# Low parts of the projection weights on VectorE instead of GpSimd, in the prompt's attention

**Profile.** How to read it: one execution, slowest core, us unless ns; L and a number is a source line. 1 busy time by engine, 2 the same in 40 slices (tenths; PEclk the granted TensorE clock), 3 DMA queues, 4 the chain that set the end, 5 groups by cost and what they waited for, 6 DMA issues and landing times. The chain is left out here.

```text
span 2620.5 us, 51046 instructions
## 1 busy us (share of the span) xinstructions
PE 2308.7 (88%) x21174; PEld 2102.2 (80%) x21174; DVE 1187.0 (45%) x2330; ACT 790.7 (30%) x1494; POOL 441.7 (17%) x239
## 2 busy tenths in 40 slices
PE   5999999999999999999999789999246637999996
PEld 4998989898988888899999777888223327999996
DVE  4244545444454545348898144444223425443223
ACT  4343333333332332122222344544111113232111
POOL 0000000000000000001100499999200000000000
PEclk8999999999999999999999899999668877999998
DMA  3321222222221212268775513221575632342232
GB/s 116 98 83 60 83 64 75 64 79 60 80 79 60 80 62 85 75 198 287 226 254 186 153 57 93 69 85 44 164 236 170 189 115 103 124 146 106 102 101 93
DMA packets 124556, 301.65 MB, mean 115 GB/s; under 512 B 24218, under 2 KB 37156, under 8 KB 118596
## 3 DMA queue, kind: packets, MB, share of 16 engines
q1 hardware_dynamic: 97972, 242.44, 29.1%
q0 software_dynamic: 7696, 32.78, 3.6%
q10 hardware_dynamic: 18688, 23.59, 2.8%
HBM read 261.55 MB, written 45.54 MB: 117 GB/s over the span
## 5 line engine op out<-in xcount | busy, mean ns | idle before, releaser
L177 PE MATMUL acc<-xh,w_hi 128*128 128x272 f32 x3008 | 670.5, 304 | 24.0 <-DVE xl L433 12.0
L177 PE MATMUL acc<-xh,w_lo 128*128 128x272 f32 x3008 | 624.8, 289 | 0.0
L177 PE MATMUL acc<-xl,w_hi 128*128 128x272 f32 x3008 | 623.8, 289 | 0.0
L177 PEld LDWEIGHTS acc<-xh,w_hi 128*128 128x128 f32 x3008 | 472.1, 190 | 76.0 <-issue 45.4
L177 PEld LDWEIGHTS acc<-xl,w_hi 128*128 128x128 f32 x3008 | 475.7, 190 | 0.0
L177 PEld LDWEIGHTS acc<-xh,w_lo 128*128 128x128 f32 x3008 | 473.4, 190 | 0.0
L160 DVE TENSOR_TENSOR w_lo<-w_raw,w_hi 128x1024 fp32r<-128x1024 f32 x166 | 203.2, 1224 | 412.6 <-ACT w_hi L152 411.5
L152 ACT ACTIVATE w_hi<-w_raw 128x1024 fp32r<-128x1024 f32 x188 | 198.5, 1056 | 301.1 <-PE acc L177 245.7
L1171 DVE SCALAR_TENSOR_TENSOR b_C<-b_rows,b_pos_s,b_C 128x512 f32<-128x512 f32 x240 | 162.4, 743 | 0.0
L893 PE MATMUL rbank<-m 64*64 64x64 f32 x3840 | 130.9, 220 | 1.1 <-DVE m L584 1.1
L893 PEld LDWEIGHTS rbank<-m 64*64 64x64 f32 x3840 | 118.8, 135 | 15.2 <-issue 3.8
(11 more groups left out here) (386 smaller groups left out, 3350.6 us busy)
## 6 DMA issues: line engine op xcount, KB each, us to landing
w_raw<-in_w_all SPq DMA_DIRECT2D x188, 512.0 KB, 3.6
b_rows<-in_cmp_rows SPq DMA_DIRECT2D x128, 256.0 KB, 3.7
d_kv<-in_sel_kv SPq DMA_DIRECT2D x128, 256.0 KB, 2.9
m_w<-in_w_mo SPq DMA_DIRECT2D x32, 1024.0 KB, 5.7
m_gates<-tmp_uT SPq DMA_DIRECT2D x16, 544.0 KB, 3.7
out_s_win<-in_win_in POOLq DMA_DIRECT2D x8, 1016.0 KB, 5.8
tmp_uT<-ub POOLq DMA_DIRECT2D x24, 272.0 KB, 2.3
tmp_uT<-ub ACTq DMA_DIRECT2D x23, 272.0 KB, 2.6
```

Of the source, the lines that this page charges most:

```text
L177: ins = self.nc.tensor.matmul(acc[:, c, 0:HALF], w[:, k % KH, :], x[:, k, c * HALF:(c + 1) * HALF], start=(k == 0 and m == 0), stop=(k == ...
```

**Timings so far.**

| | before |
|---|---|
| median of 3 runs | 2625.93 us (2620.84 to 2628.12) |
| profiled execution, its own time | 2622.69 us |
| its span | 2620.5 us |
| busy over the span | TensorE 88%, VectorE 45%, ScalarE 30%, GpSimd 17% |
| 1600 to 1650 us, in the attention | TensorE 46.33, VectorE 22.31, ScalarE 24.32, GpSimd 49.22 us of 50 |
| high part of a half on ScalarE (L152) | 1056 ns each |
| exponential of a unit (L1612), 128 of them | 554 ns each, on average over its four widths |

**Task.**

```python
xn = rms_norm(x, norm_in)
u = jnp.einsum('btd,dc->btc', xn, w_in)            # (544 x 2048) x (2048 x 12k)
u_a, u_b, u_m = jnp.split(u, [A_COLS, A_COLS + B_COLS], axis=-1)
o_a, S_new, shift_new = rwkv7_mixer(u_a, ...)      # a scan over tokens
...
o_b = nsa_mixer(q, gates, cmp_all, sel_all, win_all, ...)  # softmax attention, 16 heads, three branches
...
merged = gate_a * (o_a @ w_pa) + gate_b * (o_b @ w_pb)
h = x + merged.astype(x.dtype) @ w_o
```

**Patch.**

`low` is called by VectorE in `attend_prompt` and no longer by GpSimd. GpSimd's `between`, which issued low parts after each of the 72 sample steps, goes. VectorE gets a `background(upto)` in the manner of ScalarE's: it issues the low parts whose place among TensorE's pieces has come, at the stage's start, after the samples' first steps, in each unit between the maxima of the next unit and the reciprocal of this one, and at the end.

```diff
--- before.py
+++ after.py
@@ -1324,16 +1324,12 @@
         act.wait_ge(var_in, 1)
         nc.scalar.activation(var[:, :], var[:, :], ACT.Sqrt, bias=eps[:, 0:1], scale=1.0 / HD).then_inc(act_done, 1)
 
-    def pool_steps(pool, between):
+    def pool_steps(pool):
         tt = nc.gpsimd.tensor_tensor
-        chained = same_engine(pool, pool_chain)
+        link = same_engine(pool, pool_chain)
         pool.wait_ge(ready, 1)
         pool.wait_ge(act_done, 2)
         pool.wait_ge(state_in, 16)
-
-        def link(ins):
-            chained(ins)
-            between()
 
         def row_sums(out):
 
@@ -1412,7 +1408,6 @@
 ROWS = [(g, r) for g in range(G_KV) for r in range(REP)]
 NU = len(ROWS) * N_TILE
 PROMPT_PIECES, START_PIECES = PIECES * (N_CHUNK - KEY_CHUNKS), 16
-POOL_STEPS = 72
 LOWEST = 1e20
 
 
@@ -1562,20 +1557,8 @@
             for j in range(2):
                 ins = nc.gpsimd.memset(vc[j][:, :, :], 0.0)
             ins.then_inc(zeroed, 1)
-            lows, steps = [W.h0 + 2], [0]
-            LOWS = W.h_ahead - W.h0 - 2
-
-            def between():
-                steps[0] += 1
-                while lows[0] < W.h_ahead and (lows[0] - W.h0 - 4) * POOL_STEPS <= steps[0] * LOWS:
-                    W.low(pool, lows[0])
-                    lows[0] += 1
             load_samples(pool)
-            between()
-            samples_steps(pool, between)
-            while lows[0] < W.h_ahead:
-                W.low(pool, lows[0])
-                lows[0] += 1
+            samples_steps(pool)
 
         @block.scalar
         def _(act):
@@ -1669,6 +1652,13 @@
         def _(dve):
             v = nc.vector
             link = same_engine(dve, chain)
+            lows = [W.h0 + 2]
+
+            def background(upto):
+                while lows[0] < W.h_ahead and HALF_PIECES * (lows[0] - W.h0 - 2) <= upto:
+                    W.low(dve, lows[0])
+                    lows[0] += 1
+
             def maxes(u):
                 w, t = divmod(u, N_TILE)
                 for k in range(2):
@@ -1707,8 +1697,10 @@
                 v.scalar_tensor_tensor(out=out[g % 2][:, t, r, :], in0=o(2), scalar=coef[:, u % 4, 1:2],
                                        in1=part[u % 2][:, :], op0=ALU.mult, op1=ALU.add).then_inc(ev_dve, 1)
             enter(dve)
+            background(4)
             v.memset(tiny[:, :], 1e-30).then_inc(tiny_set, 1)
             samples_dve(dve)
+            background(START_PIECES)
             row_maxes(0)
             maxes(0)
             row_inverse(0)
@@ -1717,6 +1709,7 @@
                 w, t = divmod(u, N_TILE)
                 if u + 1 < NU:
                     maxes(u + 1)
+                background(place["T0", u])
                 dve.wait_ge(exp_done, 2 * u + 2)
                 v.reciprocal(inv[:, u % 4, :], sums[:, u % 4, :]).then_inc(inv_ready, 1)
                 dve.wait_ge(pe_jobs, done_at["T1", u])
@@ -1728,6 +1721,7 @@
                 if w + 1 < len(ROWS) and t == 3:
                     row_inverse(w + 1)
             outs(NU - 1)
+            background(PROMPT_PIECES)
             samples_dve_end(dve)
 
         @block.tensor
```

**Forecast.** The prediction took TensorE to set the end of the prompt's attention, the only place the change acts. About +4.5 us for late high parts and -1.5 us for waits and sooner loads gave +3 us: 2629 us, range 2621 to 2642.

**Outcome.** The kernel now needs 1.6% more time.

| | before | after |
|---|---|---|
| median | 2626.04 us (2620.84 to 2628.12, 4 runs) | 2669.64 us (2659.16 to 2676.25, 4 runs) |
| ratio to before | | 1.0165, 95% interval 1.0122 to 1.0209 |
| span of the profiled execution | 2620.5 us | 2661.2 us |
| last attention output ends on VectorE | 1852.48 us | 1892.27 us |

The account below looks back on a forecast made before the run.

Parts of the forecast that it names:

- the price of a low part on VectorE: Prompt's attention: each of the 22 low parts moved to VectorE takes 1.226 us there, 27 us in all.
- the five low parts ahead of the first scores: Attention's start: they fall in a stretch that waits for weight loads anyway, so they were taken to cost nothing.
- VectorE has room: Softmax loop: VectorE's waits, 97.7 us for value products and 52.1 us for turned scores, absorb ready cases and most late ones.
- The waits for ScalarE's high part: Softmax loop: about half of 17 low parts wait; 0.5 us left over for 8 or 9 late cases, about +4.5 us.
- the strongest way to slower: Softmax loop: late cases pass 2 us each to TensorE through the next score's bank, 9 x 2 us plus knock-on, 2645 us.
- The sooner release of the raw weights' buffers: Stage's start: first weight loads released about 1 us sooner; with the vanished small waits for GpSimd's low parts, -1.5 us.
- the waits for GpSimd: Attention: TensorE's small waits for GpSimd's late low parts, 0.7 us in all, go; counted within the -1.5 us.
- GpSimd's end is off the path: Attention's end: GpSimd's last step ends over 1.8 us before VectorE's last output, so the 52 us GpSimd loses gain nothing.

**Why the prediction was wrong.**

The prediction said 2629 us (2621 to 2642), no change beyond 0.3%; it was 2669.64 us, 1.65% slower.

- **The main cause, and the step that failed: the price of a low part on VectorE.** A low part is the subtraction of a half's high part from its weights. The prediction took 1.226 us for each of the 22, from four cases just ahead of the stage. There GpSimd was idle. It gave GpSimd's running operations no part in that price. In the stage GpSimd is in one operation after another, of up to 8.9 us, and a low part, which reads two inputs from SBUF, stands while such an operation runs: the 22 took 84.6 us, not 27.0, with single ones up to 9.83 us. Each of the stretched ones ended 1.08 or 1.09 us after GpSimd's operation. With GpSimd's chain put off until all low parts were out, each took 1.23 us again. With its long operations cut in quarters the longest was 3.05 us, and the kernel took 2621.63 us. With each low part replaced by a reduction of the same size that reads the raw weights alone, at the same place and with the same waits, none took over 1.222 us, and the kernel took 2618.56 us (the kernel before: 2622.84 us beside these runs). Either takes the whole loss away. That GpSimd's running operation is what holds a low part is shown by this; that it takes two inputs in SBUF to be held rests on the one replacement, which changed the kind of instruction too, and on the row maxima and outputs, which read one input from PSUM and kept their 0.28 to 0.69 us. The Trainium skill states the rule in "SBUF — State Buffer", section "Who interferes with whom": a VectorE instruction with two SBUF inputs contends with a GpSimd instruction that reads SBUF, and the second to issue blocks for the whole of the first. The trace agrees with that rule, in both directions: low parts up to 9.83 us in place of 1.23, GpSimd's operations 7.92 in place of 7.06 us.
- **Where it sits.** The kernel with that reduction shows what the change would cost without holds. Its last attention output at 1846.7 us is 45.6 us earlier than after the change. 13.1 us of that are at the start, where three low parts (3.71, 9.83, 5.47 us) stand ahead of the first row maxima; the prediction had put the five low parts ahead of the first scores at nothing. 32.5 us are in the loop of 64 units, where five low parts over 4 us are 31.6 us above their price. In these 32.5 us TensorE stood idle for 23.7 us more, and its same matmuls ran 8.8 us longer, at a granted clock of 0.94 of 2.4 GHz in place of 0.97.
- **That VectorE has room was right, but for short holds only.** It waited 1.5 us each time for the value products before the change. With GpSimd's operations in quarters the loop was as long as without holds (354.1 us), with low parts of up to 3.05 us in it. The one of 9.77 us did not fit: TensorE then stood for 5.11 us, and its granted clock, 1.00 before that pause, was 0.50 (1.2 GHz) in the 4.5 us after it.
- **The waits for ScalarE's high part, for which the prediction had 4.5 us and which it named as the strongest way to slower, cost nothing that shows.** Their number was right: in 8 of the 17 low parts of the loop VectorE waits for the high part. They are longer than was said, 28.4 us in 8 times in the kernel with the reduction, 3.6 us each ahead of the 1.2 us, where 2 to 4 us was to hold both. Yet the attention ended earlier than before the change, by 5.8 us in that kernel and by 6.0 us in the one in which GpSimd's steps come after all low parts. What the waits cost and what the sooner release below gains were not told apart; together they are a gain of 5.8 us, where the prediction had a loss of 3 us.
- **The sooner release of the raw weights' buffers was right in direction and, as far as it shows, too small.** It was put at 1.5 us together with the waits for GpSimd. In the kernel with the reduction the stage ends 5.8 us earlier than before the change (1846.7 against 1852.5 us). 2.3 us of it are at the first exponential (1492.6 against 1494.9 us): the high part ahead of it starts at 1489.8 us in place of 1492.6, and both times a load of raw weights released it. In the loop, ScalarE's waits for raw weights, 8.9 us in two times before, are gone in the kernel with the reduction. That these waits make up the other 3.5 us is not shown; it was not tried by itself.
- **That GpSimd's end is off the path was right.** Its last step ended 38 us earlier, and no engine is seen to wait for it. (The margin before the change was 1.75 us, not over 1.8.)

**What to carry to other kernels.**

Before work is moved from GpSimd to VectorE while GpSimd stays busy, count the SBUF inputs of the moved instruction: with two of them its duration is its own plus what is left of GpSimd's running operation, so price it from a stretch in which both engines run, or from the length of GpSimd's longest operation. The row maxima and outputs of this loop read one input from PSUM, and none of them showed a hold, before or after. If both have to run, cut GpSimd's operations until the longest hold fits into VectorE's usual wait (here pieces of 2.4 us, with waits of 1.5 us on average and up to 3.1 us), or put the moved work where the engine has one SBUF input.

**What the runs showed of the hardware.**

- The hold is whole, not a slowdown: all 17 stretched low parts ended 1.08 or 1.09 us after GpSimd's operation ended, wherever in it they had begun. That is 0.15 us less than the 1.23 us that one takes by itself.
- Who begins first wins, and the loser is not served any sooner for being short: a 1.23 us instruction that began 0.19 us behind an 8.88 us one took 9.77 us, while a long one, when it came second, lost only some 0.9 us (7.92 in place of 7.06 us). The held low part was served ahead of GpSimd's next operation, which began 0.08 us after the last one ended.
- What the holds add up to depends on where the two engines' instructions meet: with GpSimd's steps begun 12.4 us later, at 1492.48 in place of 1480.10 us, the three low parts at the start took 1.2 us each, but the 17 in the loop 75.48 in place of 63.30 us, and the kernel took 2664.85 us. The runs spread over 17.1 us with holds (2659.16 to 2676.25, 4 runs) and over 5.4 us with the reduction in place of the low part (10 runs); that the holds make this spread fits, but no run shows it.
- A held instruction counts as busy, not as waiting: from 1600 to 1650 us VectorE is busy for 30.53 us, where it had 22.31 us before, and no list of waits names the hold. It shows in the spread of one instruction of one shape (1.22 to 9.83 us).
